# A smaller store for the router's turned queries, another order of gather slots, and head 0 routed earlier beside the last product

### Which function is being tuned?

```python
def peer(xn, w_pq, sub_keys1, sub_keys2, expert_u, expert_v):
    q = (xt @ w_pq).reshape(T, PEER_HEADS, 2, PEER_DKEY // 2)
    s1 = jnp.einsum('thd,nd->thn', q[:, :, 0], sub_keys1)
    s2 = jnp.einsum('thd,nd->thn', q[:, :, 1], sub_keys2)
    v1, i1 = lax.top_k(s1, PEER_TOPK)
    v2, i2 = lax.top_k(s2, PEER_TOPK)
    cand = (v1[..., :, None] + v2[..., None, :]).reshape(T, PEER_HEADS, PEER_TOPK * PEER_TOPK)
    cidx = (i1[..., :, None] * PEER_NKEYS + i2[..., None, :]).reshape(T, PEER_HEADS, PEER_TOPK * PEER_TOPK)
    top_s, pos = lax.top_k(cand, PEER_TOPK)
    eidx = jnp.take_along_axis(cidx, pos, axis=-1)
    gate = jax.nn.softmax(top_s, axis=-1)
    ...
    u = expert_u[e_c]
    a = jnp.einsum('td,thkd->thk', x_c, u)
    w = g_c * jax.nn.gelu(a, approximate=False)
    return jnp.einsum('thk,thkd->td', w, expert_v[e_c])
```

### Which lines change?

The turned queries (`xt_pq`) had a place of 16 x 256 elements a partition for all four chunks, in what are slots 12 and 13. Now they have 4 x 256 elements in the extra part of the arena, and every chunk writes the same place. So slots 12 and 13 no longer wait for the last steps of the layer (`turned`), and `SLOTS` puts them third and fourth: the first six gathers (slots 10 to 15) have no wait of their own beyond the routing. The steps `rq` and `rs` move from units 2 and 4 of a chunk to 1 and 2 (chunk 1) or 2 and 3 (chunks 2 and 3), and the pieces of head 0's routing on VectorE move up, the last one from unit (2, 3) to unit (1, 7).

```diff
--- before.py
+++ after.py
@@ -150,7 +150,7 @@
 BESIDE_CO = {(0, 1): [("p", 3)], (0, 3): [("o", 6), ("o", 7), ("co", 4), ("co", 5)], (0, 5): [("co", 6), ("co", 7)],
              **{(n, 3): [("h2", 2 * n - 2), ("h2", 2 * n - 1)] for n in (1, 2, 3)}}
 BESIDE_PQ = {(0, 4): [("h2", 6), ("h2", 7)],
-             **{(n, j): [(kind, 2 * n - 2), (kind, 2 * n - 1)] for n in (1, 2, 3) for j, kind in ((2, "rq"), (4, "rs"))}}
+             **{(n, j + (n > 1)): [(kind, 2 * n - 2), (kind, 2 * n - 1)] for n in (1, 2, 3) for j, kind in ((1, "rq"), (2, "rs"))}}
 AFTER_PQ = [("rq", 6), ("rq", 7), ("rs", 6), ("rs", 7)]
 
 
@@ -183,7 +183,7 @@
 
 
 
-        SLOTS = [10, 11, 14, 15, 9, 0, 2, 8, 5, 7, 1, 3, 4, 6, 12, 13]
+        SLOTS = [10, 11, 12, 13, 15, 14, 9, 0, 2, 8, 5, 7, 1, 3, 4, 6]
         assert (RAW_AT, PROJ_AT, FREE_AT) == (8 * D, 10 * D, 14 * D)
         arena = sb("arena", [P, EXTRA_AT + EXTRA])
         at_start = nc.alloc_sbuf_tensor_at
@@ -204,7 +204,7 @@
         gain_wide = arena[:, FREE_AT:FREE_AT + D]
         cross_v = tiled(arena[:, V_AT:MAP_END])
         mem_rows = cross_v
-        xt_pq = arena[:, PROJ_AT + KB * SEQ:FREE_AT].rearrange("p (k n) -> p k n", k=KB)
+        xt_pq = arena[:, EXTRA_AT:EXTRA_AT + 4 * SEQ].rearrange("p (k n) -> p k n", k=4)
         xt32 = arena[:, XT:XT + KB * SEQ].rearrange("p (k n) -> p k n", k=KB)
         expert_rows = arena[:, 0:ROWS * D].rearrange("p (s n) -> p s n", s=ROWS)
         after_rows = arena[:, ROWS * D:MAP_END]
@@ -476,12 +476,11 @@
 
             first_waits = {
                 0: (weights_used, L_pq.u0),
-                4: (split_lo, UNITS - 2),
-                5: (weights_used, UNITS - 4),
-                7: (split_lo, UNITS),
-                8: (weights_used, UNITS - 2),
-                10: (weights_used, UNITS),
-                14: (turned, n_groups)}
+                6: (split_lo, UNITS - 2),
+                7: (weights_used, UNITS - 4),
+                9: (split_lo, UNITS),
+                10: (weights_used, UNITS - 2),
+                12: (weights_used, UNITS)}
             assert UNITS % RING == 2
 
             def gather(head, i, parity):
@@ -608,8 +607,8 @@
                     group_hi(g, j, xt_b, None)
                 if kind in ("k", "q", "rq") and j % 2:
                     act.wait_ge(turned, g + 1)
-                    to = {"k": mt, "q": xt32, "rq": xt_pq}[kind]
-                    act.copy(to[:, 2 * j:2 * j + 2, :].rearrange("p k n -> p (k n)"),
+                    to, kb = {"k": (mt, 2 * j), "q": (xt32, 2 * j), "rq": (xt_pq, 2 * j % 4)}[kind]
+                    act.copy(to[:, kb:kb + 2, :].rearrange("p k n -> p (k n)"),
                              group_bank(g)[:, :]).then_inc(turned_free[g % 4], 1)
                 if kind == "s":
 
@@ -733,7 +732,7 @@
             for kind, j in AFTER_CQ:
                 step(kind, j)
             product(L_co, BESIDE_CO)
-            product(L_pq, BESIDE_PQ, N_H2, {**residual_norm(N_H2, 2), (1, 6): stage_first})
+            product(L_pq, BESIDE_PQ, N_H2, {**residual_norm(N_H2, 2), (1, 3): stage_first})
             for kind, j in AFTER_PQ:
                 step(kind, j)
 
@@ -919,8 +918,8 @@
                     group_lo(g, j, xt_b, None)
                 if kind in ("k", "q", "rq") and j % 2 == 0:
                     dve.wait_ge(turned, g + 1)
-                    to = {"k": mt, "q": xt32, "rq": xt_pq}[kind]
-                    dve.tensor_copy(to[:, 2 * j:2 * j + 2, :].rearrange("p k n -> p (k n)"),
+                    to, kb = {"k": (mt, 2 * j), "q": (xt32, 2 * j), "rq": (xt_pq, 2 * j % 4)}[kind]
+                    dve.tensor_copy(to[:, kb:kb + 2, :].rearrange("p k n -> p (k n)"),
                                     group_bank(g)[:, :]).then_inc(turned_free[g % 4], 1)
                 if kind == "s":
                     dve.wait_ge(turned, g + 1)
@@ -1134,9 +1133,9 @@
             dve.wait_ge(made_consts, 3)
             dve.wait_ge(gain_landed, 16)
             product(L_pq, BESIDE_PQ, norm=N_H2, others={
-                (0, 7): lambda: norm_of(N_H2, [(T, D)]), (1, 0): lambda: token_rows(0), (1, 6): lambda: token_rows(1),
-                (1, 7): lambda: (own.wait(), route_half(0, 0)), (2, 0): lambda: route_half(0, 1),
-                (2, 1): lambda: route_cands(0), (2, 2): lambda: route_best(0), (2, 3): lambda: route_ids(0, 0)})
+                (0, 7): lambda: norm_of(N_H2, [(T, D)]), (1, 0): lambda: token_rows(0), (1, 1): lambda: token_rows(1),
+                (1, 3): lambda: (own.wait(), route_half(0, 0)), (1, 4): lambda: route_half(0, 1),
+                (1, 5): lambda: route_cands(0), (1, 6): lambda: route_best(0), (1, 7): lambda: route_ids(0, 0)})
             for kind, j in AFTER_PQ:
                 step(kind, j)
 
@@ -1360,7 +1359,7 @@
                     for q in range(2):
                         group_out(pe, STEP_G["rq", 2 * n + q])
                     for k in range(4):
-                        ins = pe.matmul(to[:, k * P:(k + 1) * P], xt_pq[:, 4 * n + k, t * P:(t + 1) * P],
+                        ins = pe.matmul(to[:, k * P:(k + 1) * P], xt_pq[:, k, t * P:(t + 1) * P],
                                         keys_T[:, k % 2, :], start=True, stop=True)
                 ins.then_inc(turned, 1)
 
```

### What did one profiled run look like?

The page is one execution under the profiler, slowest core; times in us unless marked ns, Lnnn a source line. Parts: engine busy times, 40 slices in busy tenths (PEclk is TensorE's granted clock), DMA queues, the critical chain, the costliest instruction groups (busy, mean ns, idle before and its releaser), DMA issues.

```text
span 2125.3 us, 16317 instructions
## 1 busy us (share of the span) xinstructions
PE 1319.3 (62%) x5018; PEld 899.7 (42%) x5018; DVE 1521.3 (72%) x1918; ACT 507.7 (24%) x820; POOL 904.5 (43%) x539
## 2 busy tenths in 40 slices
PE   8999999999999999235405405405405415315315
PEld 6888888888877888112202202202202102102102
DVE  5566655556545555997797797797797797797795
ACT  6545444454533453201101101101101101101101
POOL 2000000000000002777686686686685575686671
PEclk9999999999999999677757657657757667667667
DMA  8665444455553557999999999999999999999997
GB/s 270 192 183 183 155 147 148 139 173 185 174 176 109 187 178 284 422 422 421 422 422 422 422 422 422 422 422 422 421 422 421 423 422 422 422 422 422 422 421 293
DMA packets 148975, 684.23 MB, mean 322 GB/s; under 512 B 12888, under 2 KB 15280, under 8 KB 82864
## 3 DMA queue, kind: packets, MB, share of 16 engines
q0 software_dynamic: 73728, 536.90, 60.7%
q1 hardware_dynamic: 74400, 144.22, 21.3%
q10 hardware_dynamic: 784, 2.30, 0.3%
HBM read 681.28 MB, written 2.10 MB: 322 GB/s over the span
## 4 chain that ended last, share of the span: by engine, by line
PE 53%; DMA 23%; issue 8%; POOL 8%; DVE 7%; ACT 1%; POOLq 0%; DVEq 0%; SPq 0%; ACTq 0%
DMA arena<-in_expert_u_dram,expert_id 17%; PE bank L1421 14%; PE bank L1235 11%; PE bank L1237 11%; PE bank L1236 11%; POOL arena L502 8%; DMA arena<-in_expert_v_dram,expert_id 6%; DVE arena L1147 4%; PE bank L1337 1%; DVE h L1167 1%; PE bank L1344 1%; PE bank L1355 1%; DMA arena<-in_w_pq_dram 1%; PE bank L1301 1%; DMA h<-in_x_dram 0%
## 5 line engine op out<-in xcount | busy, mean ns | idle before, releaser
L1421 PE MATMUL bank<-arena 128*128 128x512 f32 x1024 | 477.7, 630 | 774.2 <-ACT arena L764 774.2
L502 POOL DMA_INDIRECT arena<-in_expert_u_dram,expert_id x256 | 450.3, 1759 | 1066.2 <-PE bank L1237 773.9
L1421 PEld LDWEIGHTS bank<-arena 128*128 128x128 f32 x1024 | 206.4, 203 | 1044.8 <-ACT arena L764 598.2
L1147 DVE CUSTOM_DVE_ANT_0 arena<-arena 128x2048 f32<-128x2048 f32 x256 | 583.3, 2290 | 38.8 <-DMA arena<-in_expert_u_dram,expert_id 37.9
L844 DVE TENSOR_TENSOR w_lo<-arena,w_hi 128x1024 fp32r<-128x1024 f32 (+1 forms) x266 | 322.5, 1213 | 315.0 <-ACT w_hi L555 313.7
L502 POOL DMA_INDIRECT arena<-in_expert_v_dram,expert_id x256 | 438.9, 1714 | 79.9 <-issue 77.7
L1167 DVE SCALAR_TENSOR_TENSOR h<-arena,h 128x2048 f32<-128x2048 f32 x128 | 301.0, 2352 | 176.3 <-DMA arena<-in_expert_v_dram,expert_id 163.0
L555 ACT CAST w_hi<-arena 128x1024 fp32r<-128x1024 f32 (+1 forms) x266 | 275.8, 1037 | 321.0 <-PE bank L1237 309.9
L1235 PE MATMUL bank<-w_hi,xt_a_hi 128*128 128x512 f32 (+1 forms) x768 | 305.8, 398 | 0.0
L1237 PE MATMUL bank<-w_hi,xt_a_lo 128*128 128x512 f32 (+1 forms) x768 | 298.0, 388 | 0.0
L1236 PE MATMUL bank<-w_lo,xt_a_hi 128*128 128x512 f32 (+1 forms) x768 | 297.2, 387 | 0.0
(11 more groups left out here) (185 smaller groups left out, 923.5 us busy)
## 6 DMA issues: line engine op xcount, KB each, us to landing
arena<-in_w_in_dram SPq DMA_DIRECT2D x56, 512.0 KB, 4.2
arena<-in_w_cv_dram SPq DMA_DIRECT2D x32, 512.0 KB, 3.7
arena<-in_w_ck_dram SPq DMA_DIRECT2D x32, 512.0 KB, 3.7
arena<-in_w_out_dram SPq DMA_DIRECT2D x32, 512.0 KB, 3.8
arena<-in_w_cq_dram SPq DMA_DIRECT2D x32, 512.0 KB, 3.8
arena<-in_w_co_dram SPq DMA_DIRECT2D x32, 512.0 KB, 3.8
arena<-in_w_pq_dram SPq DMA_DIRECT2D x32, 512.0 KB, 3.9
arena<-in_expert_u_dram,expert_id POOLq DMA_INDIRECT x256, 24.5
```

Of the source, the lines that this page charges most:

```text
L502: pool.indirect_dma_start(out=expert_rows[:, SLOTS[k], :], out_offset=None, in_=table[:, :], in_offset=bass.IndirectOffsetOnAxis(ap=expert ...
L1147: dve.tensor_tensor_reduce(expert_rows[:, SLOTS[k], :], expert_rows[:, SLOTS[k], :], mt_rows[:, t, :], 1.0, 0.0, ALU.mult, ALU.add, act_in ...
L1421: ins = pe.matmul(bank[CHUNKS * t + c][:, :], diag[:, k, :], expert_rows[:, SLOTS[k], c * NCH:(c + 1) * NCH], start=(first and k == 0), st ...
```

### What were the times without the change?

| | |
|---|---|
| median of three runs | 2126.0 us (2125.62 to 2126.33) |
| the profiled execution's own time | 2127.06 us |
| its span in the profile | 2125.3 us |
| TensorE busy | 1319.3 us (62%) |
| VectorE busy | 1521.3 us (72%) |
| GpSimd busy | 904.5 us (43%) |
| software DMA queue (the gathers) | 73728 packets, 536.90 MB, 60.7% of the engines' span |
| DMA rate, slices of 53 us from the 17th to the 39th | 421 to 423 GB/s |
| DMA rate, the 14th to 16th slice | 187, 178, 284 GB/s |

### Faster or slower?

New time over old: 1.002, so close to no change.

| | before | after |
|---|---|---|
| median | 2126.4 us (13 runs, 2125.6 to 2127.6) | 2130.9 us (13 runs, 2129.0 to 2133.1) |
| ratio to before | | 1.002, 95% interval 1.0013 to 1.0028 |
| the profiled execution's own time | 2127.06 us | 2130.9 us |
| its span in the profile | 2125.3 us | 2129.1 us |
| first dot product of head 0 starts | 854.8 us | 859.9 us |

The changed kernel is slower by 4.5 us. The last two lines split that: the first dot product (the start of the part that the gathers bound) comes 5.1 us later, and the part behind it is 1.3 us shorter.

What follows compares the result with a forecast made beforehand. It took the gather stream on the DMA engines as the bound, with VectorE's dot products holding the chain from 854.8 us. Terms: 2126.0 - 1.1 (usable reserve) - 0.3 (last product) = 2124.6 us, range 2121.3 to 2127.2.

Steps and rivals of the forecast that it cites:

- the size of what leaves the stream: Beside the last product (w_pq): two more gathers go out early, so 5.0 us of DMA time leave the stream behind 837 us.
- only about 1.1 us of it can be used: At head 1's eighth gather: the reserve is 8.4 - 7.3 = 1.1 us; the other 3.9 us become idle DMA time.
- the term for the last product: In w_pq: the burst held up a weight load and the key products by about 1 us; earlier, perhaps 0.3 us returns.
- its strongest rival: In w_pq: the longer burst starves weight loads beyond their three-unit lead, 6.8 us later, giving 2131.7 us; chance of slower 0.08.
- The rival that the moved steps themselves make TensorE wait: In w_pq, from the experiments: moved `rq` and `rs` delay TensorE whatever the gathers do; about 2130 us without new slots; no chance given.
- the 5.0 us could be used in full: At head 1: if its slots come free in time, all 5.0 us are won, 2121.0 us; chance of over 0.2% faster 0.17.

### Why was the prediction wrong: the burst starved the product that it ran beside?

**The main cause.** With the six gathers issued at once from 805.5 us the DMA engines ran at 411 GB/s from 812 to 832 us, and the loads of the last product's weights came 5.1 to 6.0 us apart, while TensorE uses a unit in 2.7 us. The lead of three units, by which weights are loaded and split ahead of TensorE, was used up. TensorE waited 0.6 us for a weight unit and 2.8 us for a copy that stood behind a late unit in VectorE's order, and then ran at the low level of its clock for about 3 us. All that moved the first dot product from 854.8 to 859.9 us, and the end with it. The same kernel with the same six gathers spread over the product, from the third on one for every two units, started its dot products at 854.8 us and took 2125.2 us, where the changed kernel took 2130.9 us.

**Right: the size of what leaves the stream, while the product is not disturbed.** The prediction said that two more gathers would be through before 837 us, worth 5.0 us of DMA time. Six gathers did go out by 813.5 us, where there were four. With the six spread, the DMA engines moved 328 GB/s from 800 to 837 us, with the kernel before 272: 2.1 MB more, or 4.9 us. In the changed kernel it was 307 GB/s, 1.3 MB more, because the loads were late. By 860 us the changed kernel had only 0.2 MB left of it (316 and 312 GB/s from 800 us), as the gathers behind the six wait for steps of the last product, which now ended later: the tenth went out at 847.9 us, and at 846.8 us before. Counted from its first dot product, which came 5.1 us later, it still was 0.6 + 5.1 = 5.7 us ahead.

**Right: that only about 1.1 us of it can be used.** The prediction read from the eighth gather of head 1 (8.4 us to land, where one into an empty queue took 7.3 us) that the stream had a reserve of 1.1 us there, because the slots of head 1 (the second of the 16 virtual heads) come free by a chain of dot products and combining that does not move. From the first dot product to the end of the span the kernel before took 1270.5 us; with the six early gathers it took 1269.2 us (the changed kernel), 1269.3 us (new slots alone) and 1269.4 us (gathers spread), that is 1.1 to 1.3 us less each time. With only the small steps and the routing moved, and still four gathers in the burst, it took 1270.8 us. Each of these is one trace. The same gather landed in 7.2 us in the changed kernel, and with the gathers spread the DMA engines lost 5.1 us from 910 to 935 us of the 6.3 us that they were ahead at 910 us. That the number came out so close has some luck in it. The 7.3 us were taken from a gather at 837.3 us, beside the last loads, and such a time is no constant: the first gather of all took 8.3 us at 805.5 us in the changed kernel and, where every gather was held back and no load was left beside it, 5.8 us at 842.2 us. In head 1 itself the gathers that met a queue run dry took 6.7 to 7.2 us in the changed kernel, which would put the reserve at 8.4 - 7.2 = 1.2 us to 8.4 - 6.7 = 1.7 us.

**Wrong: the term for the last product.** The prediction put it at 0.3 us gained: it took the burst's delay of a load (12.7 us on the chain before, about 1 us at the key products) as something that shrinks when the burst comes earlier. It cost 5.1 us at the first dot product. With that term the sum is 2126.4 + 5.1 - 1.3 = 2130.2 us, beside 2130.9 us measured. The prediction named this as its strongest rival, with 2131.7 us, but held it unlikely. Two things were overlooked:

- An earlier burst finds more loads still to come, not fewer. The casts that start when a unit has landed show the spacing of the loads. With four gathers at 805 us the loads came 5.8 and 4.8 us apart and TensorE had no wait for them; with six at 816 us they came 6.0 and 4.8 us apart, and the time rose by 2.0 us (2128.2 us); with six at 805.5 us they came 5.7, 6.0 and 5.1 us apart, and it rose by 4.5 us. With the four of the kernel before, at 816.6 us, they came 4.6 us apart. The traces of the two halves of the change have the first dot product 0.8 us earlier (small steps and routing moved) and 2.3 us later (store and slot order), and that of both together 5.1 us later: six gathers and many loads still to come cost more together than apart. The times say the same less firmly, 0.9 us (not resolved), 2.0 and 4.5 us. The two kernels with six gathers differ in the places of the small steps too, so that the number of outstanding loads makes the difference between them is argued, not shown.
- The lead of three units is not the slack of everything. In this kernel's order of instructions on ScalarE and VectorE the copy of a finished chunk out of its bank, and the copies of turned queries, stand behind the split of a unit three ahead. TensorE needs them two units after the chunk's end. With the gathers held back the cast of the late unit started at 822.6 us, in the changed kernel at 831.3 us: 8.7 us late, and the wait for the copy was 2.8 us, against 0.6 us for weights as such.

**The added price of a wait: the clock.** Of the 5.5 us by which the changed kernel's first dot product comes behind that of the same kernel with every gather held back until the last unit is split (859.9 and 854.4 us), 3.4 us are waits (2.8 + 0.6). After the wait until 834.4 us the granted clock was 0.50, that is 1.2 GHz and not 2.4, from 835 to 838 us: six matmuls came 0.43 us apart, where 0.23 us is usual, 6 x 0.20 = 1.2 us, and the eight transposes took 1.47 us and not 0.87, 0.6 us more. Together 5.2 us. With the new store and slot order alone one wait of 2.6 us did the same: the clock was 0.50 from 839 to 841 us, and the 16 key products behind the wait took 3.58 us and not 2.02.

**Why the loads got so little.** That the loads lose their share beside gathers is what the casts show. The page of the profile gives 536.90 MB in 73728 packets for the gathers, 7.3 KB each, and 144.22 MB in 74400 packets for the queue of the loads, 1.9 KB each. At 6.0 us for a load of 524 KB the loads had 87 GB/s, a fifth of 422 GB/s. The Trainium skill, on the page DMA: Bandwidth & Descriptors, in the section Queues, rings and completion order, says that each DMA engine takes turns between its queues, a whole packet at a time. As an estimate, if turns were equal and sized like the profile's packets, the loads would get 1.9 / (1.9 + 7.3) = 21% of the rate; the widest spacing agrees with it, the spacings of 4.6 and 4.8 us (114 and 109 GB/s, 27 and 26%) are above it. No run changed the sizes, so this reason for the share is argued, not shown.

**The rival that the moved steps themselves make TensorE wait** falls: with the steps and the routing moved and the old slots kept, the kernel took 2127.2 us (ratio 1.0004, 0.9995 to 1.0013), and TensorE's waits came to 3.0 us, as with the kernel before (2.9 us). With the steps moved, the new slots, and the gathers held back or spread, they were 3.0 us too.

**What stays open.** Whether the 5.0 us could be used in full if head 1's slots came free sooner was not tried; and the spread gathers' 1.1 us below the kernel before is within the interval of the timed runs (0.9986 to 1.0004), and the runs of the kernel before differ by 2.0 us among themselves, so it rests on single traces: the 1269.2 to 1269.4 us with six early gathers, against 1270.5 and 1270.8 us with four.

### What carries over to other kernels?

A transfer that is made early beside a product is free only as long as the product's own loads land in time: compare the spacing of the loads during an existing burst with the time that the engine takes for a unit, and count how many loads are still to come. If early transfers can be tied to the product's progress, spread them; here that turned a loss of 4.5 us into none. And work moved ahead in a stream that looked saturated was worth no more here than the smallest reserve further down: it can be read from how long a transfer takes to land where the stream waits for free buffers, against transfers that met an empty queue under the same load.

### What did the runs show of the hardware that was not expected?

- Beside six queued gathers a load of 524 KB came every 4.8 to 6.0 us, beside four every 4.6 to 5.8 us; with no gather about (740 to 815 us of the kernel before) a load takes 3.8 us from issue to landing, and several overlap.
- A wait of 2.8 us of TensorE, after one of 0.6 us that had ended 3.0 us before it began, was followed by a granted clock of 0.50 (1.2 GHz) for about 3 us, which cost another 1.8 us, over half of the waits themselves. With the new store and slot order alone a wait of 2.6 us, with no other wait in the 20 us before it, was followed by 0.50 for about 3 us too. A wait of 1.1 us in the same place, in the kernel before, was followed by 1.00.
- A gather of 1.05 MB that found no gather in front of it landed 5.8 to 8.6 us after its issue: 8.6 us at 838.5 us in the changed kernel, beside late loads, and 5.8 us at 842.2 us with the gathers held back, where no load was left.
